# The half swap of a rotary embedding: from a TensorE permutation to two VectorE products over crossed halves

## The chip, the cores and the metric

One core of one Trainium2 chip runs the whole program in one launch. The metric is the device time of a launch in microseconds (us). TensorE (PE in the profile, PEld for its weight loads) multiplies matrices, VectorE (DVE) and ScalarE (ACT) do elementwise work, GpSimd (POOL) squares and adds a few tiles, SyncE (SP) issues the loads. The five engines run their own instruction queues in order and meet at semaphores. SBUF is the on-chip memory with 128 rows (partitions), PSUM the banks into which TensorE writes. Outcomes are told in three classes: faster or slower by over 0.3%, which is 5.8 us of the time before, and within 0.3%.

## The reference, cut to what matters

The input is `x` of 256 tokens by 1024 features. It goes through two blocks of two layers each. The first block (attention with three branches) is not touched. Each layer of the second block is a feed-forward part, a "mixer" part with three mixers side by side (retention, stick-breaking attention, a Mamba-2 state-space model), and another feed-forward part. Only retention is touched, and of it only the rotary embedding of q and k, with 4 heads of 128 features:

```python
def rope(x, pos):
    half = x.shape[-1] // 2
    inv_freq = ROPE_BASE ** (-jnp.arange(half, dtype=jnp.float32) / half)
    ang = pos[:, None] * inv_freq[None, :]
    cos = jnp.cos(ang)[None, :, None, :]
    sin = jnp.sin(ang)[None, :, None, :]
    x1 = x[..., :half].astype(jnp.float32)
    x2 = x[..., half:].astype(jnp.float32)
    return jnp.concatenate([x1 * cos - x2 * sin, x1 * sin + x2 * cos], axis=-1)

# in retention, for each of the 2 layers
    q = rope(q.reshape(B, S, H, Dh), pos)
    k = rope(k.reshape(B, S, H, Dh), pos) * (Dh ** -0.5)
```

Every result row is the row times cos, plus the row 64 places away times plus or minus sin.

## The kernel before, in words

**Layout.** Activations lie transposed: features in the 128 rows, the 256 tokens along the row. The retention's `r_q` and `r_k` are tiles of 128 rows by 4 heads by 256 tokens in fp32, so one head fills all 128 rows, and the two halves of the rotary embedding are rows 0 to 63 and rows 64 to 127.

**Order of the work.** A class `Order` writes out a list of steps by hand (`second_block`, `mixers`, from line 405). Every engine then walks the same list and issues what it has to do for each step; `twice` runs the walk once without issuing, to learn the semaphore values, and once for real. So the order within each engine's queue is the order of the list, and an engine that waits holds back all that follows in its queue.

**Weights.** For each weight panel SP loads 1 MB (`sync_load`, L1655), ScalarE rounds it to the high part (`scalar_prepare`, L928, a CAST), VectorE subtracts to get the low part (`vector_prepare`, L934), and TensorE multiplies in three products for each block (`parts`, L781 to L783). VectorE also computes the conditioning vectors from 1 MB loads (`vector_modulate`, L914).

**The mixers.** Stick-breaking and Mamba are chains of small steps; the big products (`dense`) for the other tiles are filled in between, by a `Filler` that a pipeline advances one bank at a time. The filler contains the rotations:

```python
            for product, rotated in ((r_k, "r_q"), (r_v, "r_k")):
                for i, _ in enumerate(product):
                    self.add("rotate", l, rotated, 2 * i)
                    yield
```

So behind each of the two banks of `r_k` two heads of `r_q` are rotated, and behind each bank of `r_v` two heads of `r_k`: 4 rotations in a layer, 8 in all. Beside them runs the Mamba pipeline: for each pair of heads VectorE makes logs of a map (L2536, L2538, L2539), ScalarE takes the exponential (L2082), VectorE multiplies (L2546, two instructions), TensorE multiplies with the map (L984, L985), VectorE gathers (L2330, L2335), GpSimd squares (L2572).

**A rotation before.** TensorE multiplies two heads (128 rows by 512 columns, fp32, which takes two matmul instructions) with a permutation matrix `swap64` into a PSUM bank of the ring `turned` (L1789 to L1793; the profile puts both instructions on L1792). VectorE (`vector_rotate`, L2515 to L2527) multiplies that bank by the sine table into `tmp` (L2522), multiplies the heads by the cosine table in place (L2525), waits for its own last result, and adds `tmp` (L2527). `tmp` is the first half of the tile `hidden`. The ring `turned` has two banks; stick-breaking (`stick_ring`, `stick_values_ring`), the token transposes of Mamba (`turn_x`, L1849 to L1853) and norms take turns in it. The results of the rotation are needed by `retain` (L1887 to L1891), at the end of the mixers.

**A near relative in the first block.** `vector_rope` (L1594 to L1606) rotates 32 rows, rows 64 to 95, in the same three steps (L1601 from PSUM, L1604, L1606), between instructions that work on all 128 rows.

**After the mixers' maps.** A norm follows: TensorE sums squares (L854), VectorE and ScalarE take the inverse root (L884 to L894, L903), TensorE spreads it (L867), VectorE scales (L2342), and ScalarE and VectorE split the result (L941, L945) ahead of `retain`'s map (L2352).

Of the kernel before, what the change touches and what calls it, by code (L numbers as in the profile page):

```python
# [20 lines left out]
ALU = mybir.AluOpType  # L21
# [3 lines left out]
P = 128  # L25
T = 256
# [47 lines left out]
def columns(sizes):  # L74
    at, out = 0, {}
    for name, n in sizes:
# [5 lines left out]
CONST_SIZES = {  # L82
    "both": [("ident", P), ("ones", P)],
    "first": [("swap16", 32), ("dist", TRI), ("causal", TRI), ("cos32", T), ("sin32", T)],
    "second": [("swap64", P), ("cos128", T), ("sin128", T), ("decay", RH * TRI), ("before", TRI),
               ("before_neg", TRI), ("upto_min", P), ("le", P), ("gt", P), ("neg_ge", P), ("neg_ones", P)]}
CONST_AT = {n: (group, at) for group, sizes in CONST_SIZES.items() for n, at in columns(sizes)[0].items()}
CONST_WIDTH = {n: w for sizes in CONST_SIZES.values() for n, w in sizes}
# [572 lines left out]
class Program:  # L661
# [1109 lines left out]
    def tensor_second(self):  # L1771
        pe, b = self.pe, self.b
        for what, *at in self.steps:
# [10 lines left out]
                self.tensor_pair(*at)  # L1784
            elif what == "pad":
                self.tensor_empty([self.pairs])
            elif what == "rotate":
                l, name, c = at
                bank = self.turned.take(("rotate", l, name, c))  # L1789
                pe.wait_ge(self.act_wrote, ("bank", (name, l, c // 2), 0))  # L1790
                pe.wait_ge(*self.turned.free(("rotate", l, name, c)))
                pe.do.matmul(bank[:, :], self.k("swap64"), b[name][:, c:c + 2, :], start=True, stop=True).then_inc(  # L1792
                    *self.filled.inc(("rotate", l, name, c)))  # L1793
            elif what == "stick":
                l, = at
                pe.wait_ge(self.constants_loaded, "second")
# [716 lines left out]
                                        ALU.mult).then_inc(*self.dve_wrote.inc(("da", l)))  # L2513

    def vector_rotate(self, l, name, c):  # L2515
        dve, both, bank = self.dve, self.b[name][:, c:c + 2, :], self.turned.tile(("rotate", l, name, c))
        table = lambda n: self.heads(self.k(n), 1).to_broadcast([P, 2, T])
        tmp = self.heads(self.b["tmp"], 2)
        dve.wait_ge(self.filled, ("rotate", l, name, c))
        if name == "r_k" or c:  # L2520
            dve.wait_ge(self.dve_wrote, ("rotated", l, name if c else "r_q", 0 if c else 2))
        dve.do.tensor_tensor(tmp, self.heads(bank[:, :], 2), table("sin128"), ALU.mult).then_inc(  # L2522
            *self.dve_wrote.inc(("rotate_sin", l, name, c)))
        self.turned.emptied(("rotate", l, name, c), self.dve_wrote, ("rotate_sin", l, name, c))
        dve.do.tensor_tensor(both, both, table("cos128"), ALU.mult).then_inc(*self.dve_wrote.inc())  # L2525
        dve.wait_ge(self.dve_wrote, LAST)
        dve.do.tensor_tensor(both, both, tmp, ALU.add).then_inc(*self.dve_wrote.inc(("rotated", l, name, c)))  # L2527
# [72 lines left out]
def constants():  # L2600

    f = np.float32
    c = {}
    i = np.arange(P)
    c["ident"] = np.eye(P, dtype=f)
    c["ones"] = np.ones((P, P), f)
    c["swap64"] = (i[:, None] == (i[None, :] + 64) % P).astype(f)
    s16 = np.zeros((P, 32), f)
    j = np.arange(32)
    s16[64 + (j + 16) % 32, j] = 1.0  # L2610
    c["swap16"] = s16

    def tri(fn):

        k = np.arange(T)
        return np.concatenate([fn(i[:, None], k[None, :P]), fn(P + i[:, None], k[None, :])], 1).astype(f)

    def tri_t(fn):

        t = np.arange(T)  # L2620
        return np.concatenate([fn(i[:, None], t[None, :]), fn(P + i[:, None], t[None, P:])], 1).astype(f)
    c["dist"] = tri(lambda q, k: np.where(k <= q, q - k, 1e33))
    c["causal"] = tri(lambda q, k: np.where(k <= q, 0.0, NEG))

    def rotary(base_row, rows, freqs):
        pos = np.arange(T, dtype=f)
        ang = (pos[:, None] * freqs[None, :]).astype(f)
        cos, sin = np.cos(ang).T, np.sin(ang).T
        cc, ss = np.zeros((P, T), f), np.zeros((P, T), f)
        cc[base_row:base_row + rows] = np.concatenate([cos, cos])  # L2630
        ss[base_row:base_row + rows] = np.concatenate([-sin, sin])
        return cc, ss
    fr = (f(10000.0) ** (-np.arange(0, ROPE, 2, dtype=f) / f(ROPE))).astype(f)
    c["cos32"], c["sin32"] = rotary(64, 32, fr)
    fr = (f(10000.0) ** (-np.arange(64, dtype=f) / f(64))).astype(f)
    c["cos128"], c["sin128"] = rotary(0, 128, fr)
    decay = []
    for h in range(RH):
        lg = math.log1p(-(2.0 ** (-5.0 - h)))
        decay.append(tri_t(lambda s, t: np.where(s // 64 <= t // 64, np.exp(lg * np.abs(t - s)), 0.0) * RD ** -0.5))  # L2640
    c["decay"] = np.concatenate(decay, 1)
    c["before"] = tri_t(lambda s, t: s < t)
    c["before_neg"] = tri_t(lambda s, t: np.where(s < t, 0.0, NEG))
    c["upto_min"] = np.where(i[:, None] <= i[None, :], 0.0, NEG).astype(f)
    c["le"] = (i[:, None] <= i[None, :]).astype(f)
    c["gt"] = (i[:, None] > i[None, :]).astype(f)
    c["neg_ge"] = -(i[:, None] >= i[None, :]).astype(f)
    c["neg_ones"] = -np.ones((P, P), f)
    return {f"constants_{group}": np.ascontiguousarray(np.concatenate([c[n] for n, _ in sizes], 1))
            for group, sizes in CONST_SIZES.items()}  # L2650
# [55 lines left out]
```

## Time and profile before

| | |
|---|---|
| median of 3 runs | 1920.81 us |
| the three runs | 1919.28, 1920.81, 1924.45 us |
| profiled execution, first to last instruction (span) | 1919.6 us |
| PE busy | 1839.1 us (96%) |
| PEld busy | 1774.3 us (92%) |
| DVE busy | 1327.5 us (69%) |
| ACT busy | 959.1 us (50%) |
| POOL busy | 61.7 us (3%) |
| mean granted TensorE clock | 0.976 of full |

For the profiled execution the span is the time that is shown; no separate device time stands beside it. The median of the runs is 1.2 us above the span, and the three runs lie 5.2 us apart.

How to read it: a matmul's end is modelled, so a "busy" PE includes overlap and is no proof that PE is the bound. What bounds a stretch is read from the chain that ended last: it is followed back from the last instruction to whatever released each step, or to the instruction before it on its engine. An instruction's duration is longer than the distance to the next start where two instructions overlap in the pipeline; in a queue that is never idle, it is the distance from start to start that costs time.

### The profile page before, as it was taken

How to read it: one execution, taken by the hardware profiler on the slowest of the kernel's cores; microseconds unless marked ns; L12 is line 12 of the kernel's file. 1: busy time of each engine (PE TensorE's matmuls, PEld its weight loads, DVE VectorE, ACT ScalarE, POOL GpSimd, SP SyncE). 2: the span in 40 equal slices, each digit the busy share in tenths (PEclk: the TensorE clock that was granted, in tenths of full speed). 3: DMA queues.
4: the chain of work that ended last, by engine and by line, in shares of the span. 5: the costliest groups of instructions: out<-in, count | busy, mean ns of one | idle time of the engine just before them, and what ended most of it. 6: DMA issues, size and time to landing. Idle time of an engine off the chain costs nothing.

```text
span 1919.6 us, 34151 instructions
## 1 busy us (share of the span) xinstructions
PE 1839.1 (96%) x15048; PEld 1774.3 (92%) x15048; DVE 1327.5 (69%) x1807; ACT 959.1 (50%) x1322; POOL 61.7 (3%) x76
## 2 busy tenths in 40 slices
PE   7999999899989997999999999999999999999998
PEld 7988989799879997999999899999999999899998
DVE  5667777766776777766676867666766676857664
ACT  5565555445645545544456345444544456345443
POOL 0000100000001001000000010001000000010000
PEclk9999999899999998999899999999999899999998
DMA  7445355473463563666456345666566456245662
GB/s 314 176 173 211 149 214 209 166 284 139 179 236 138 188 245 139 237 260 258 165 215 242 114 151 179 256 254 242 192 258 255 170 218 241 112 152 176 250 257 108
DMA packets 59283, 389.69 MB, mean 203 GB/s; under 512 B 6656, under 2 KB 9472, under 8 KB 15232
## 3 DMA queue, kind: packets, MB, share of 16 engines
q1 hardware_dynamic: 59136, 387.52, 53.5%
q8 instruction: 118, 1.93, 0.4%
q14 instruction: 29, 0.24, 0.0%
HBM read 386.45 MB, written 1.05 MB: 202 GB/s over the span
## 4 chain that ended last, share of the span: by engine, by line
PE 65%; DVE 22%; ACT 11%; issue 1%; DMA 1%; SPq 0%; DVEq 0%; ACTq 0%
PE banks L781 16%; PE banks L782 15%; PE banks L783 15%; DVE weights_split L934 9%; ACT weights_split L928 5%; PE bank L782 4%; PE bank L783 4%; PE bank L781 4%; DVE weights L914 1%; ACT map L1369 1%; DVE xbc L2388 1%; ACT map L1375 1%; DVE map_stat L1561 1%; DMA weights<-in_weights 1%; PE banks L984 1%
## 5 line engine op out<-in xcount | busy, mean ns | idle before, releaser
L934 DVE TENSOR_TENSOR weights_split<-weights,weights_split 128x2048 fp32r<-128x2048 f32 (+3 forms) x306 | 656.6, 2147 | 337.9 <-ACT weights_split L928 336.6
L928 ACT CAST weights_split<-weights 128x2048 fp32r<-128x2048 f32 (+3 forms) x306 | 542.4, 1776 | 96.4 <-PE bank L783 70.3
L781 PE MATMUL banks<-u,weights_split 128*128 128x256 f32 (+1 forms) x1648 | 463.0, 281 | 6.9 <-DVE weights_split L934 3.6
L782 PE MATMUL banks<-u,weights_split 128*128 128x256 f32 (+1 forms) x1648 | 458.8, 278 | 0.0
L783 PE MATMUL banks<-u,weights_split 128*128 128x256 f32 (+1 forms) x1648 | 458.5, 278 | 0.0
L781 PE MATMUL banks<-x,weights_split 128*128 128x256 f32 x1056 | 304.6, 288 | 28.4 <-DVE weights_split L934 10.0
L781 PEld LDWEIGHTS banks<-u,weights_split 128*128 128x128 f32 (+1 forms) x1648 | 310.4, 188 | 9.6 <-DVE weights_split L934 4.0
L782 PEld LDWEIGHTS banks<-u,weights_split 128*128 128x128 f32 (+1 forms) x1648 | 310.6, 188 | 0.4
L783 PEld LDWEIGHTS banks<-u,weights_split 128*128 128x128 f32 (+1 forms) x1648 | 310.6, 188 | 0.4
L782 PE MATMUL banks<-x,weights_split 128*128 128x256 f32 x1056 | 298.4, 283 | 0.0
L783 PE MATMUL banks<-x,weights_split 128*128 128x256 f32 x1056 | 298.1, 282 | 0.0
L781 PEld LDWEIGHTS banks<-x,weights_split 128*128 128x128 f32 x1056 | 203.2, 192 | 39.0 <-DVE weights_split L934 10.2
L914 DVE CUSTOM_DVE_ANT_0 weights<-weights,cond,small_parameters 128x1024 f32<-128x1024 f32 x160 | 204.6, 1279 | 3.2 <-DMA weights<-in_ada 2.5
L782 PEld LDWEIGHTS banks<-x,weights_split 128*128 128x128 f32 x1056 | 203.1, 192 | 0.3
L783 PEld LDWEIGHTS banks<-x,weights_split 128*128 128x128 f32 x1056 | 203.3, 193 | 0.0
L781 PE MATMUL bank<-y,weights_split 128*128 128x256 f32 x720 | 199.6, 277 | 0.0
L783 PE MATMUL bank<-y,weights_split 128*128 128x256 f32 x720 | 199.3, 277 | 0.0
L782 PE MATMUL bank<-y,weights_split 128*128 128x256 f32 x720 | 199.3, 277 | 0.0
L782 PEld LDWEIGHTS bank<-y,weights_split 128*128 128x128 f32 x720 | 135.2, 188 | 0.0
L781 PEld LDWEIGHTS bank<-y,weights_split 128*128 128x128 f32 x720 | 135.1, 188 | 0.0
L783 PEld LDWEIGHTS bank<-y,weights_split 128*128 128x128 f32 x720 | 135.1, 188 | 0.0
L781 PE MATMUL banks<-y,weights_split 128*128 128x256 f32 (+1 forms) x448 | 128.0, 286 | 0.9 <-DVE y L945 0.7
(339 smaller groups left out, 3023.8 us busy)
## 6 DMA issues: line engine op xcount, KB each, us to landing
weights<-in_weights SPq DMA_DIRECT2D x262, 1024.0 KB, 6.4
weights<-in_ada SPq DMA_DIRECT2D x80, 1024.0 KB, 4.8
weights<-in_weights SPq DMA_DIRECT2D x36, 512.0 KB, 5.0
weights<-in_weights SPq DMA_DIRECT2D x4, 576.0 KB, 6.2
constants_second<-in_constants_second SPq DMA_DIRECT2D x1, 1792.0 KB, 10.0
weights<-in_weights SPq DMA_DIRECT2D x2, 640.0 KB, 7.4
h<-in_x SPq DMA_DIRECT2D x2, 512.0 KB, 5.2
out<-xbc SPq DMA_DIRECT2D x4, 256.0 KB, 2.2
```

What stands on the lines that cost most here:

```text
L781: pe.matmul(out, left[0], right[0], start=start, stop=False, **more)
L782: pe.matmul(out, left[0], right[1], start=False, stop=False, **more)
L783: return pe.matmul(out, left[1], right[0], start=False, stop=stop, **more)
L914: dve.do.tensor_tensor_reduce(rows, rows, self.cond[:, :], 1.0, bias, ALU.mult, ALU.add, self.mods[:, col:col + 1]).then_inc(*self.dve_wro ...
L928: act.do.copy(split[:, 0, 0:n], raw[:, 0:n]).then_inc(*self.act_wrote.inc(("weights", key)))
L934: dve.do.tensor_tensor(split[:, 1, 0:n], raw[:, 0:n], split[:, 0, 0:n].bitcast(F32), ALU.subtract).then_inc(*self.dve_wrote.inc(("weights" ...
L984: pe.do.matmul(out, v[:, 0, cols], weights[:, 0:T], start=True, stop=False)
L1369: act.do.activation(probs[:, lo:hi], probs[:, lo:hi], ACT.Exp, bias=st[:, i:i + 1], accum_out=st[:, 2 + i:3 + i]).then_inc(*self.act_wrote ...
L1375: act.do.activation(probs[:, lo:hi], probs[:, lo:hi], ACT.Copy, scale=st[:, 4 + i:5 + i]).then_inc(*self.act_wrote.inc(*[("normalised" if ...
L1561: dve.do.tensor_reduce(st[:, i:i + 1], probs[:, lo:hi], AX.X, ALU.max, negate=True).then_inc(*self.dve_wrote.inc(("maxima", name)))
L2388: dve.do.scalar_tensor_tensor(dst[:, c, :], src[:, c, i:i + T], tap(i), dst[:, c, :], ALU.mult, ALU.add).then_inc(*self.dve_wrote.inc(*[(" ...
```

## The change

The permutation matrix and the TensorE step go. VectorE's sine product becomes two products of 64 rows each, that read the heads directly: rows 64 to 127 times the table into rows 0 to 63 of `tmp`, and rows 0 to 63 into rows 64 to 127. So that both inputs of each product start at the same row, the sine table is stored with its halves exchanged. The first product waits for ScalarE's copy of the heads in place of the TensorE result, and a wait of VectorE for its own last result is added ahead of the cosine product, which overwrites what the sine products read. The ring `turned` is no longer taken by rotations, and the table of constants is 128 columns (64 KB) smaller.

```diff
@@ CONST_SIZES
-    "second": [("swap64", P), ("cos128", T), ("sin128", T), ("decay", RH * TRI), ("before", TRI),
+    "second": [("cos128", T), ("sin128", T), ("decay", RH * TRI), ("before", TRI),
@@ tensor_second
-            elif what == "rotate":
-                l, name, c = at
-                bank = self.turned.take(("rotate", l, name, c))
-                pe.wait_ge(self.act_wrote, ("bank", (name, l, c // 2), 0))
-                pe.wait_ge(*self.turned.free(("rotate", l, name, c)))
-                pe.do.matmul(bank[:, :], self.k("swap64"), b[name][:, c:c + 2, :], start=True, stop=True).then_inc(
-                    *self.filled.inc(("rotate", l, name, c)))
@@ vector_rotate
-        dve, both, bank = self.dve, self.b[name][:, c:c + 2, :], self.turned.tile(("rotate", l, name, c))
+        dve, both = self.dve, self.b[name][:, c:c + 2, :]
         table = lambda n: self.heads(self.k(n), 1).to_broadcast([P, 2, T])
+        sin, halves = table("sin128"), (slice(0, 64), slice(64, P))
         tmp = self.heads(self.b["tmp"], 2)
-        dve.wait_ge(self.filled, ("rotate", l, name, c))
+        dve.wait_ge(self.act_wrote, ("bank", (name, l, c // 2), 0))
         if name == "r_k" or c:
             dve.wait_ge(self.dve_wrote, ("rotated", l, name if c else "r_q", 0 if c else 2))
-        dve.do.tensor_tensor(tmp, self.heads(bank[:, :], 2), table("sin128"), ALU.mult).then_inc(
-            *self.dve_wrote.inc(("rotate_sin", l, name, c)))
-        self.turned.emptied(("rotate", l, name, c), self.dve_wrote, ("rotate_sin", l, name, c))
+        for rows, other in zip(halves, halves[::-1]):
+            dve.do.tensor_tensor(tmp[rows], both[other], sin[other], ALU.mult).then_inc(*self.dve_wrote.inc())
+        dve.wait_ge(self.dve_wrote, LAST)
         dve.do.tensor_tensor(both, both, table("cos128"), ALU.mult).then_inc(*self.dve_wrote.inc())
         dve.wait_ge(self.dve_wrote, LAST)
         dve.do.tensor_tensor(both, both, tmp, ALU.add).then_inc(*self.dve_wrote.inc(("rotated", l, name, c)))
@@ constants
-    c["swap64"] = (i[:, None] == (i[None, :] + 64) % P).astype(f)
...
-    c["cos128"], c["sin128"] = rotary(0, 128, fr)
+    c["cos128"], sin128 = rotary(0, 128, fr)
+    c["sin128"] = np.roll(sin128, 64, 0)
```

## Rows read from the trace of the kernel before

**Rows 1.** The page, part 1 (busy) and part 4 (chain that ended last).

```profile
PE 1839.1 (96%) x15048; PEld 1774.3 (92%) x15048; DVE 1327.5 (69%) x1807; ACT 959.1 (50%) x1322; POOL 61.7 (3%) x76
...
PE 65%; DVE 22%; ACT 11%; issue 1%; DMA 1%; SPq 0%; DVEq 0%; ACTq 0%
```

**Rows 2.** The chain in order of time, layer 0: start us, length us, what.

```profile
1046.61 2.29 DVE weights_split L934
1048.90 0.60 DVE hidden L2522
1049.50 0.61 DVE r_q L2525
1050.13 0.69 DVE r_q L2527
...
1054.17 0.64 PE bank L1869 x4
...
1062.50 0.60 DVE hidden L2522
...
1100.71 1.24 PE bank L867 x4
...
1106.48 0.70 PE banks L984 x2
```

**Rows 3.** The chain of layer 1: first and last of its four rotations.

```profile
1625.57 0.60 DVE hidden L2522
...
1660.02 0.60 DVE hidden L2522
```

**Rows 4.** Line L1792, and TensorE's timeline at the first swap.

```profile
L1792 PE MATMUL bank<-r_q,constants_second x8: 590/592/593, 1046.6 to 1637.8; 128*128 128x512 f32 x8
...
1046.57 1.02 PE L1792 MATMUL bank<-r_q,constants_second 128*128 128x512 f32 x2
1047.43 0.59 PE L984 MATMUL banks<-weights_t,s_v 128*128 128x256 f32 x2
```

**Rows 5.** VectorE's timeline at a layer-0 rotation: start, duration, instruction, [idle before <-releaser].

```profile
1070.65 2.29 DVE L934 TENSOR_TENSOR weights_split<-weights,weights_split 128x2048 fp32r<-128x2048 f32 x1
1072.85 0.68 DVE L2522 TENSOR_TENSOR hidden<-bank,constants_second 128x512 f32<-128x512 f32 x1
1073.45 0.68 DVE L2525 TENSOR_TENSOR r_k<-r_k,constants_second 128x512 f32<-128x512 f32 x1
1074.17 0.69 DVE L2527 TENSOR_TENSOR r_k<-r_k,hidden 128x512 f32<-128x512 f32 x1
1074.78 0.47 DVE L2330 SCALAR_TENSOR_TENSOR xbc_in<-xbc,small_parameters,banks 128x256 f32<-128x256 f32 x1
```

**Rows 6.** VectorE's timeline in the first block, around instructions on rows 64 to 95.

```profile
193.03 0.69 DVE L1606 TENSOR_TENSOR b_q<-b_q,tmp 32x512 f32<-32x512 f32 x1
193.75 2.29 DVE L934 TENSOR_TENSOR weights_split<-weights,weights_split 128x2048 fp32r<-128x2048 f32 x1
196.07 0.69 DVE L1601 TENSOR_TENSOR tmp<-bank,constants_first 32x512 f32<-32x512 f32 x1
196.68 0.67 DVE L1604 TENSOR_TENSOR b_q<-b_q,constants_first 32x512 f32<-32x512 f32 x1
```

**Rows 7.** TensorE's timeline, layer 0: its waits for VectorE late in the mixers.

```profile
1080.00 0.65 PE L984 MATMUL banks<-weights_t,xbc_in 128*64 128x256 f32 x2 [0.63 <-DVE weights_t L2546]
...
1090.42 0.65 PE L984 MATMUL banks<-weights_t,xbc_in 128*64 128x256 f32 x2 [1.19 <-DVE weights_t L2546]
...
1100.71 1.22 PE L867 MATMUL bank<-constants,statistics 128*128 128x128 f32 x4 [1.89 <-DVE statistics L894]
```

**Rows 8.** Windows of 0.5 us: length, PE, PEld, DVE, ACT, POOL busy, clock, DMA share, GB/s.

```profile
1099.50:1100.00 0.50, 0.00 (x0) 0.00 (x0) 0.23 (x3) 0.20 (x1) 0.00 (x0) 1.00 0.00 0
1100.00:1100.50 0.50, 0.00 (x0) 0.00 (x0) 0.40 (x4) 0.00 (x0) 0.00 (x0) 0.71 0.00 0
1100.50:1101.00 0.50, 0.29 (x1) 0.30 (x2) 0.50 (x2) 0.00 (x0) 0.00 (x0) 0.50 0.00 0
...
1103.50:1104.00 0.50, 0.50 (x6) 0.50 (x6) 0.12 (x1) 0.35 (x1) 0.00 (x0) 0.88 0.58 213
```

## The prediction

> **What bounds the kernel now.** I read the page first. TensorE is busy 96% of the span, and one would guess that any matmul taken away is time won [rows 1]. But the same page says that the chain which ended last runs on TensorE for 65% only, with 22% on VectorE and 11% on ScalarE [rows 1]. So the question is which of these holds the stretches with the rotations. The chain in order of time answers it: at each rotation looked at it goes through VectorE's own instructions, the low part of a weight panel, then the three of the rotation, in both layers [rows 2, 3]. No swap matmul (L1792) is on it. It comes to TensorE once in between, for transposes and small products up to L1869, and goes back to VectorE; it leaves VectorE for good only at L984, at 1106.48 us [rows 2].
>
> VectorE's timeline says the same: there is no idle time ahead of L2522, so it never waited for the swapped bank [rows 5]. TensorE is the one that waits here: 0.63 us, 1.19 us and 1.89 us for VectorE in the late part of the same stage [rows 7]. A TensorE that is done earlier only waits longer.
>
> **Removed: eight swaps on TensorE.** Each is two matmul instructions. Their recorded 0.59 us each overlap; what they cost is the distance to the next matmul, 1047.43 - 1046.57 = 0.86 us [rows 4]. Eight of them are 6.9 us of TensorE time. I cost this at nothing: the cover is VectorE's chain, which TensorE waits for anyway. If the cover were gone it would be worth the whole 6.9 us. At the first rotation of a layer the stick-breaking products stand right behind the swap and come 0.86 us earlier, but their reader is VectorE, which does the rotation before it reads them. The removed turns in the PSUM ring are an even number between the same holders, one of them ahead of the stick-breaking values; with two banks the transposes still wait for VectorE's reads of the values, which follow the rotation.
>
> **Added: a second sine product and a wait on VectorE.** A half product has 64 rows but all 512 columns. The nearest rows are the 32-row products of the first block, which take 0.67 and 0.69 us for 512 columns [rows 6], against 0.68 us for 128 rows [rows 5]: rows are free, columns cost. So each half costs what the whole one did, whether from PSUM or SBUF (0.68 us for both L2522 and L2525 [rows 5]).
>
> What counts is start to start. Before [rows 5]: panel to sine 2.20 us, sine to cosine 0.60 us with nothing to wait for, cosine to add 0.72 us with a wait for VectorE's own result, add to the next 0.61 us. Together 4.13 us. A wait for the own last result thus costs 0.11 us, the overlap of two neighbours.
>
> The halves change the rows they start at: the first reads from row 64 behind a panel that started at row 0, the second reads from 0 and writes from 64. What that does is seen in the first block. From the add on rows 64 to 95 to the panel on rows 0 to 127 it is 193.75 - 193.03 = 0.72 us, where the add of [rows 5] needs 0.61 us to its follower; from a panel to a product on rows 64 to 95 it is 196.07 - 193.75 = 2.32 us, against 2.20 us [rows 6, 5]. Between two products that both work from row 64 it is 0.61 us [rows 6]. So a change of the starting rows costs about 0.11 us, as a wait does: the next one doesn't start until the last has ended.
>
> After, by these rows: panel to first half 2.32, first to second half 0.72, second half to cosine 0.72 (the added wait), cosine to add 0.72, add to the next 0.61; 5.09 us. Of the 0.96 us more, 0.60 us are the second product and 0.36 us three lost overlaps; with the chain's values (0.60, 0.71) it is 0.93 us, which I take. Eight rotations: **7.4 us**. Bounds: 0.71 us each, 5.7 us in all, if the changed rows cost nothing; 0.96 us each, 7.7 us, if the rounding is against it. That writing across the halves costs nothing by itself is not shown by a row of before; both bounds assume it, and one more 0.1 us in each half would make it 9.0 us.
>
> The Trainium skill (VectorE: DVE Perf Modes, section on two Vector instructions with no wait between them) says that an instruction whose inputs or output start in another group of 32 rows than the last ones is held until all earlier ones have finished. By that rule both halves are held, and the trace agrees with its 0.72 and 2.32 us in [rows 6]; without it the sum would be the lower bound.
>
> **Who waits for the longer rotation.** Queued behind it on VectorE are the reads of the stick-breaking values (first rotation) and the gathering and the logs of Mamba's maps (the others), for which ScalarE's exponentials and through them the next panel's CAST wait. All of these are on the chain, one behind the other, so nothing soaks the delay up before L984 at 1106.48 us. Three things could still give time back, and I count none: the loads (the chain has 1% of DMA on it [rows 1], and none in the mixers that I found), TensorE's 1.89 us of idle time ahead of L867, which is itself a wait for VectorE and moves with it [rows 7], and the 64 KB less of constants, loaded long before.
>
> **Sum.** The span is 1919.6 us; 1919.6 + 7.4 = 1927.0 us. The median of the runs lies 1.2 us higher, which gives **1928.2 us**, +0.39%. That is slower by over 0.3%, which is about what a measurement of this kernel can tell from no change, but not by much.
>
> **The rivals.**
>
> *Only the product counts, the changed rows don't.* 0.60 + 0.11 = 0.71 us each, 5.7 us, 1926.5 us, right on the border. Against it speak the two distances in [rows 6]; for it, that these are of 32-row instructions beside PSUM reads. Chance 0.13.
>
> *The clock falls earlier.* TensorE loses the 0.86 us and VectorE takes 0.93 us more, so the idle time of TensorE in each turn of the pipeline grows by up to 1.8 us, on top of 0.63 and 1.19 us [rows 7]. The granted clock fell from 1.00 to 0.50 (2.4 to 1.2 GHz) at 1100.2 us while TensorE waited for L894, and came back at 1103.6 us [rows 8]. A further fall of that length costs 1.7 us of TensorE's work, of which slack covers some; I price it at 1 us a layer, 2 us in all, 1930.2 us; two falls a layer would make it 1932.2 us. The Trainium skill (TensorE: Matmul & The Clock Gate, Part 1) has the same direction, that an idle TensorE is given half its clock. Chance 0.10.
>
> *The clock gives some back.* L867 runs at the half clock on the chain, 1.24 us for four small matmuls where four of the same shape at full clock (L1869) take 0.64 us [rows 2]. The fall there depends on when the pause comes. If in both layers it moves off the chain, up to 1.7 us each come back: 7.4 - 3.4 = 4.0 us, 1924.8 us, within 0.3%. Falls elsewhere behind the mixers can shift the same way; the three runs before are 5.2 us apart without any change. Chance 0.13.
>
> *TensorE is the bound after all (faster).* If VectorE had really waited for the swapped bank, or the stage ended with TensorE's queue, the 0.86 us of each swap would come off: 1920.8 - 6.9 = 1913.9 us. The place that decides is the idle time ahead of L2522; from 0.93 us of waiting there on, the change would win. The rows show none [rows 5]. Chance 0.02.
>
> **How the numbers follow.** My forecast has the remaining 0.62. The range 1924.6 to 1932.4 us holds it with its bounds, the border case, the clock's falls to either side, and half of what runs differ by. Slower by over 0.3% (above 1926.6 us): nine tenths of the forecast (0.56), a half of the border case (0.06), the further falls (0.10): 0.72. Faster: 0.02. Within 0.3%: the rest, 0.26.
>
> **What would show it.** No L1792. Two products of 64x512 in each rotation of about 0.68 us; the second starting 0.71 to 0.72 us behind the first, and the first 2.3 us behind the panel. VectorE busy up by 8 x 0.68 = 5.5 us, TensorE down. From the end of the panel ahead of the first rotation to L984 each layer longer by 3.7 us, so the spans from L2522 to L984 tell which case it is. It is wrong if the halves start 0.60 us apart (the border case), if they last other than 0.68 us (a price of crossing), or if the mixers get longer by less than the sum of the rotations (something soaks it up, and the wait ahead of L867 or L984 would have shrunk).

## The result, and the profile after

The changed kernel is slower: 1930.41 us median of 17 runs (1926.33 to 1935.67) against 1922.87 us of the kernel before beside it (17 runs, 1918.35 to 1930.57). The ratio is 1.0043, 95% interval 1.0034 to 1.0052, which is 8.3 us (6.5 to 10.0) of 1921 us. By the classes it is slower by over 0.3% (5.8 us). The forecast was 7.4 us and 1928.2 us, inside a range of 1924.6 to 1932.4 us.

The page of the changed kernel, parts 1 and 4, beside [rows 1]:

```profile
PE 1842.0 (95%) x15032; PEld 1781.2 (92%) x15032; DVE 1334.4 (69%) x1815; ACT 960.3 (50%) x1322; POOL 62.0 (3%) x76
...
PE 67%; DVE 21%; ACT 10%; issue 1%; DMA 0%; SPq 0%; DVEq 0%; ACTq 0%
```

TensorE has 16 instructions less and yet a larger busy time (1842.0 against 1839.1 us), and its mean granted clock is 0.971 in place of 0.976. That is the first sign that it ran somewhere at a lower clock than before. VectorE has 8 instructions and 6.9 us more.

One rotation on VectorE's timeline, the fourth of layer 0, where [rows 5] has the third; the third of the changed kernel has the same distances (start, duration, instruction; a row "x2" holds both halves):

```profile
1086.81 2.29 DVE L934 TENSOR_TENSOR weights_split<-weights,weights_split 128x2048 fp32r<-128x2048 f32 x1
1089.13 1.40 DVE L2517 TENSOR_TENSOR hidden<-r_k,constants_second 64x512 f32<-64x512 f32 x2
1090.57 0.69 DVE L2519 TENSOR_TENSOR r_k<-r_k,constants_second 128x512 f32<-128x512 f32 x1
1091.29 0.69 DVE L2521 TENSOR_TENSOR r_k<-r_k,hidden 128x512 f32<-128x512 f32 x1
1091.90 0.47 DVE L2323 SCALAR_TENSOR_TENSOR xbc_in<-xbc,small_parameters,banks 128x256 f32<-128x256 f32 x1
```

From the panel to the first half it is 2.32 us, to the cosine product 1.44 us (two starts), to the add 0.72 us, to the next instruction 0.61 us: 5.09 us in place of 4.13 us in [rows 5], 0.96 us more. There is no idle time ahead of a half.

The chain of waits in layer 0 from the first rotation on, beside [rows 2]:

```profile
1053.37 0.68 DVE y L945 x2
1054.05 0.04 issue
1054.09 1.92 PE bank L1846 x8
1056.01 0.85 PE bank L1854 x2
1056.86 0.43 PE bank L1855 x2
1057.29 0.65 PE bank L1854 x2
...
1058.16 0.46 PE bank L1862 x4
```

And the windows of the same moment (length, PE, PEld, DVE, ACT, POOL busy, granted clock, DMA share, GB/s):

```profile
1053.50:1054.00 0.50, 0.00 (x0) 0.00 (x0) 0.50 (x3) 0.00 (x0) 0.00 (x0) 1.00 1.02 426
1054.00:1054.50 0.50, 0.41 (x2) 0.41 (x3) 0.50 (x3) 0.00 (x0) 0.00 (x0) 0.69 0.85 360
1055.50:1056.00 0.50, 0.50 (x4) 0.50 (x3) 0.00 (x0) 0.28 (x1) 0.00 (x0) 0.50 0.93 393
1057.50:1058.00 0.50, 0.50 (x5) 0.46 (x3) 0.00 (x0) 0.31 (x1) 0.00 (x0) 0.90 0.00 0
```

This is the part that the sum didn't have. Counted from the start of VectorE's panel, TensorE starts its stick-breaking products 0.87 us sooner and has ended them 1.13 us sooner, and VectorE's rotation is 0.96 us longer, so TensorE waits 2.60 us in place of 0.50 us. The granted clock falls to 0.50 at 1054.2 us, just when the transposes have begun, and they and the small products behind them lie on the chain. VectorE waits 3.86 us for them ahead of the first Mamba log, where it waited 2.60 us before:

```profile
1058.65 0.35 DVE L2530 SCALAR_TENSOR_TENSOR work<-bank,cum,constants_second 128x128 f32<-128x128 f32 x1 [3.86 <-PE bank L1862]
```

One stretch serves to compare all kernels below. It goes from VectorE's first masking of stick-breaking (ahead of the panel in front of the first rotation) to the first retain map (L2352, in the changed kernel L2345). In the kernel before it takes 63.61 us in layer 0 and 63.60 us in layer 1; in the changed kernel 68.54 and 68.53 us, 4.93 us more in each. Four rotations are 4 x 0.96 = 3.84 us; the longer wait ahead of the first log is 1.26 us; 0.17 us come back in the stretch, behind the last norm. Two layers give 9.9 us, and the runs show 8.3 us. The rest of the span, outside these stretches, is 0.5 us shorter in this pair of profiles.

### The profile page after: what moved, and what is told of

Its sections match the earlier page's. It is cut to its first block, busy times and chain, and to the rows that moved or that the text cites. A ratio compares the mean times of both kernels' runs of the same rounds, so it can differ in the third digit from the quotient of the medians.

```text
span 1929.0 us, 34127 instructions
## 1 busy us (share of the span) xinstructions
PE 1842.0 (95%) x15032; PEld 1781.2 (92%) x15032; DVE 1334.4 (69%) x1815; ACT 960.3 (50%) x1322; POOL 62.0 (3%) x76
## 4 chain that ended last, share of the span: by engine, by line
PE 67%; DVE 21%; ACT 10%; issue 1%; DMA 0%; SPq 0%; DVEq 0%; ACTq 0%
PE banks L781 17%; PE banks L782 16%; PE banks L783 16%; DVE weights_split L934 8%; ACT weights_split L928 5%; PE bank L781 4%; PE bank L783 4%; PE bank L782 4%; DVE weights L914 1%; ACT map L1369 1%; DVE xbc L2381 1%; ACT map L1375 1%; DVE map_stat L1561 1%; PE bank L854 1%; PE banks L984 1%
## 5 line engine op out<-in xcount | busy, mean ns | idle before, releaser
L914 DVE CUSTOM_DVE_ANT_0 weights<-weights,cond,small_parameters 128x1024 f32<-128x1024 f32 x160 | 204.7, 1280 | 1.6 <-DMA weights<-in_ada 0.9
```

The source lines that it names most:

```text
L914: dve.do.tensor_tensor_reduce(rows, rows, self.cond[:, :], 1.0, bias, ALU.mult, ALU.add, self.mods[:, col:col + 1]).then_inc(*self.dve_wro ...
```

## The experiments

Times over the kernel before are the ratio less one, times 1921 us, with the interval. Stretches are those of layer 0 and layer 1, each less that of the kernel before.

| kernel | over the kernel before, us | stretch, us |
|---|---|---|
| changed kernel | 8.3 (6.5 to 10.0) | +4.93, +4.93 |
| changed kernel again | 8.6 (5.6 to 11.5) | +4.93, +4.93 |
| swap kept, unread | 9.6 (5.8 to 13.3) | +4.13, +4.15 |
| gap filled | 6.7 (4.4 to 9.0) | +3.85, +3.88 |
| swap away, one product | 0.8 (-1.2 to 2.9) | +1.82, +1.71 |
| sine on GpSimd | 2.5 (0.2 to 4.6) | +0.58, +1.85 |
| halves not crossed | one run, 1928.27 us | +4.25, +4.63 |
| late rotations, changed form | 9.0 (5.8 to 12.3) | see there |
| late rotations, form of before | 1.0 (-1.5 to 3.3) | see there |
| r_q in the waits, changed form | -0.6 (-2.5 to 1.3) | see there |
| r_q in the waits, form of before | 0.2 (-2.1 to 2.3) | see there |
| each form in its place | -6.0 (-8.3 to -3.7) | see there |

### The swap kept on TensorE, unread

```diff
+            elif what == "rotate":
+                bank = self.turned.take(("rotate", l, name, c))
...
+                pe.do.matmul(bank[:, :], self.k("ident"), b[name][:, c:c + 2, :], start=True, stop=True)...
@@ vector_rotate, ahead of the cosine product
+        dve.wait_ge(self.filled, ("rotate", l, name, c))
```

> The changed kernel with a TensorE matmul of 128x512 kept at each rotation, which VectorE waits for but doesn't read. Theory (the 8.2 us of the changed kernel are 7.4 us of longer rotations on VectorE, plus a clock fall ahead of Mamba's transposes, less what other falls give back): TensorE's wait of 2.6 us ahead of the first transposes (L1846 in the changed kernel) shrinks by about 0.9 us to 1.7 us, the granted clock stays at 1.00 there, the transposes take 1.3 us in place of 1.9 us, and the stretch from the add of a layer's first rotation to the first Mamba log is 1.3 us shorter a layer; 5.5 to 7.5 us over the kernel before. Rival (the swaps on TensorE are free and so is the clock): the same as the changed kernel, 8.2 us over the kernel before. Rival (the removed swaps won something): slower than the changed kernel, by up to 6.9 us.

TensorE's timeline at the first transposes:

```profile
1047.35 0.59 PE L984 MATMUL banks<-weights_t,s_v 128*128 128x256 f32 x2
...
1052.51 1.32 PE L1854 MATMUL bank<-constants,xbc 128*128 128x128 f32 x8 [1.80 <-DVE y L945]
```

The mechanism is as the theory had it: the wait is 1.80 us, the transposes take 1.32 us, the clock stays at 1.00 between 1050.5 and 1056.0 us, and VectorE's wait ahead of the log is 2.60 us again. The stretch is 0.8 us shorter than in the changed kernel, not 1.3 us: the second wait in each rotation costs 0.07 us (from the first half to the cosine product 1.51 us, not 1.44 us), and 0.2 us that came back in the changed kernel don't come back here. The total doesn't show the gain: 9.6 us, where 5.5 to 7.5 us were expected, with an interval that holds both theories. If the removed swaps had won their 6.9 us, this kernel would be at 15.2 us, above its interval, and its stretches would be longer than the changed kernel's; they are shorter.

### TensorE's wait filled with unread matmuls

```diff
@@ turn_x
+                if t == 0:
+                    idle = self.spare_bank.tiles[0]
+                    for _ in range(2):
+                        pe.do.matmul(idle[:, :], self.k("ident"), b["s_q"][:, 0:2, :], start=True, stop=True)
```

> The changed kernel with two unread fp32 matmuls of 128x512 (1.7 us together) in each layer, put into TensorE's wait ahead of Mamba's first transposes. Theory (clock): the granted clock doesn't fall there, the stretch to the first Mamba log is 1.3 us shorter a layer; 5.5 to 7.5 us over the kernel before. If the clock falls anyway, or falls later at a place on the chain, the same 8.2 us as the changed kernel. Rival (the 3.9 us that VectorE waits for TensorE ahead of the first log have another cause, such as the transposes waiting longer for banks): no shorter, and up to 1.7 us a layer longer.

```profile
1052.83 1.96 PE L1845 MATMUL banks<-squares,constants 128*128 128x512 f32 x4
1055.56 1.32 PE L1850 MATMUL bank<-constants,xbc 128*128 128x128 f32 x8 [0.77 <-DVE y L945]
```

The clock is 1.00 from 1052 to 1060 us, VectorE waits 2.59 us for the first log, and the stretch is 3.85 and 3.88 us longer than before, which is four times 0.96 us and nothing else. So the clock's part is separated from the rotations' part: adding two useless matmuls to TensorE (1.96 us in its timeline) makes each of these stretches 1.07 us shorter. The total of 6.7 us lies where the theory put it, but its interval overlaps the changed kernel's.

### The swap away alone, one product

```diff
@@ vector_rotate of the kernel before; the TensorE step is gone
-        dve.do.tensor_tensor(tmp, self.heads(bank[:, :], 2), table("sin128"), ALU.mult)...
+        dve.do.tensor_tensor(tmp, both, table("sin128"), ALU.mult)...
+        dve.wait_ge(self.dve_wrote, LAST)
```

> The kernel before with the TensorE swap taken away alone: VectorE multiplies the heads, rows not exchanged, by the sine table in one product of 128x512 (this leaves the exchange of the halves out), and waits for its own result ahead of the cosine product. Theory: the swap is worth nothing; the rotation costs only the added wait, 8 times 0.11 us, 0.9 us over the kernel before, plus up to 1.3 us a layer where the clock falls in the longer wait of TensorE: 0.9 to 3.5 us over it. Rival (TensorE is the bound and its time is won): 5 to 6 us under the kernel before.

0.8 us (-1.2 to 2.9): eight swaps, 6.9 us of TensorE time, are worth nothing. The stretch grows by 1.82 and 1.71 us: 4 x 0.12 us for the added waits, and the clock again:

```profile
1052.60 1.72 PE L1846 MATMUL bank<-constants,xbc 128*128 128x128 f32 x8 [1.76 <-DVE y L945]
...
1057.38 0.35 DVE L2529 SCALAR_TENSOR_TENSOR work<-bank,cum,constants_second 128x128 f32<-128x128 f32 x1 [4.08 <-PE bank L1862]
```

The fall came behind a wait of 1.76 us here and not behind 1.80 us in the kernel with the swap kept. The length of a wait alone doesn't decide it. The fall came at 1053.4 us, 0.8 us after the wait had ended.

### Both sine products on GpSimd

```diff
@@ gpsimd_second
+            elif what == "rotate":
...
+                for rows, other in zip(halves, halves[::-1]):
+                    pool.wait_ge(self.pool_wrote, LAST)
+                    pool.do.tensor_tensor(tmp[rows], both[other], sin[other], ALU.mult)...
@@ vector_rotate
+        dve.wait_ge(self.pool_wrote, ("rotate_sin", l, name, c))
```

> The changed kernel with both sine products on GpSimd, which is busy 3% of the time, so that VectorE does the cosine product and the add. If GpSimd is done before VectorE gets there and doesn't slow it: VectorE's rotation is 0.60 us shorter than in the kernel before, 4.8 us under it. Against it: a 128x256 square takes GpSimd some 0.6 us, so two products of 64x512 some 2.5 us, and the one panel of VectorE that overlaps a square in the kernel before takes 2.69 us in place of 2.29 us. If GpSimd's work slows VectorE's beside it by the same 0.4 us for each square's length, 1.6 us a rotation come on top: 8 us over the kernel before.

GpSimd's and VectorE's timelines behind the second rotation:

```profile
1068.88 2.73 POOL L2567 TENSOR_TENSOR hidden<-r_k,constants_second 64x512 f32<-64x512 f32 x2
```

```profile
1069.41 2.34 DVE L2534 SCALAR_TENSOR_TENSOR weights_t<-work,dt,keep_then_cb 128x256 f32<-128x256 f32 x2 [0.59 <-ACT work L2075]
...
1073.13 0.75 DVE L2534 SCALAR_TENSOR_TENSOR weights_t<-work,dt,keep_then_cb 128x256 f32<-128x256 f32 x2 [0.59 <-ACT work L2075]
```

GpSimd is in time and VectorE never waits for it, but VectorE's two map products, which read two tiles from SBUF each, take 2.34 us beside it, and 0.75 us without it: 1.6 us lost for 0.60 us saved. This happens behind the second and the third of a layer's four rotations. From the second to the third rotation it is 11.4 us from cosine product to cosine product, against 10.4 us before. The total is 2.5 us over the kernel before: better than 8, worse than none. The loss is as large as I had feared for a rotation, but it comes behind two of four and falls on other instructions than the panel's.

Layer 1 loses 1.27 us more than layer 0, and that is the clock again (a row of TensorE's timeline and one of VectorE's):

```profile
1630.84 1.32 PE L1846 MATMUL bank<-constants,xbc 128*128 128x128 f32 x8 [1.18 <-DVE y L945]
...
1635.38 0.35 DVE L2524 SCALAR_TENSOR_TENSOR work<-bank,cum,constants_second 128x128 f32<-128x128 f32 x1 [3.85 <-PE bank L1862]
```

The granted clock falls to 0.50 at 1632.4 us, behind a wait of 1.18 us that had ended 1.5 us before, and VectorE waits 3.85 us for the log. In layer 0 TensorE waits 1.23 us at the same place, the clock stays at 1.00, and VectorE waits 2.59 us.

### The halves not crossed

```diff
-            dve.do.tensor_tensor(tmp[rows], both[other], sin[other], ALU.mult)...
+            dve.do.tensor_tensor(tmp[rows], both[rows], sin[rows], ALU.mult)...
```

> The changed kernel with halves that stay on their own rows: rows 0 to 63 into rows 0 to 63 of tmp, rows 64 to 127 into 64 to 127 (this leaves the exchange of the halves out). Theory (a change of the starting rows takes away the overlap of two neighbours, about 0.11 us; crossing by itself is free): each half lasts 0.68 to 0.69 us as in the changed kernel; the first starts 2.20 us behind the panel (2.32 us in the changed kernel), since both work from row 0; the second still 0.72 us behind the first. Rival (writing to other rows than were read is what costs): 0.60 us from the first to the second half, and shorter halves.

```profile
1046.62 2.29 DVE L934 TENSOR_TENSOR weights_split<-weights,weights_split 128x2048 fp32r<-128x2048 f32 x1 [1.19 <-ACT weights_split L928]
1048.82 1.40 DVE L2517 TENSOR_TENSOR hidden<-r_q,constants_second 64x512 f32<-64x512 f32 x2
1050.26 0.69 DVE L2519 TENSOR_TENSOR r_q<-r_q,constants_second 128x512 f32<-128x512 f32 x1
```

The first half now starts 2.20 us behind the panel, the pair takes 1.44 us as before, and the halves last 683 ns in the median against 686 ns crossed. Writing to other rows than were read is free; starting at other rows than the instruction before costs 0.12 us. What I had taken from rows of 32-row instructions holds for 64 rows. The total is a single run, so these readings rest on its trace alone.

### The changed kernel again

> The changed kernel once more, beside the next two. 6.5 to 10 us over the kernel before. If the clock fall ahead of the first transposes belongs to it, its profile shows the granted clock at 0.50 behind TensorE's wait of 2.6 us and VectorE waiting 3.9 us ahead of the first log in both layers again. If the fall depends on the moment at which the wait comes, it can be missing in one profile or layer; the stretch is then 1.3 us shorter there.

8.6 us (5.6 to 11.5). VectorE waits 3.9 us ahead of the first log in both layers, and the stretches are 68.54 and 68.53 us, as in the first profile to the hundredth. In these two profiles, four stretches, the fall belongs to the changed kernel.

### Two of four rotations moved behind the retain scores

```diff
@@ mixers; both forms
+            if i < 2:
+                self.add("rotate", l, ("r_q", "r_k")[i], 2)
@@ retain waits for heads i // 2 * 2 alone
```

> The changed kernel with the rotations of heads 2 and 3 (two of four in a layer) moved from Mamba's pipeline behind retain 0 and retain 1, where the chain lies on TensorE; retain 0 and 1 wait for heads 0 and 1 alone. Theory (a rotation costs its whole VectorE time, 2.9 us, where VectorE holds the chain, and nothing where TensorE holds it): two rotations a layer come off, 4 x 2.9 = 11.6 us under the changed kernel, 3 to 4 us under the kernel before. If retain 2 has to wait for VectorE after all, up to 3 us a layer come back: level with the changed kernel less 5 us. Rival (where the rotations stand doesn't matter): the same as the changed kernel.

> The kernel before with the same two rotations moved (their swaps go to the ring of retain's scores). Theory: 4 x 1.93 = 7.7 us come off VectorE's part of the chain, and 4 x 0.86 = 3.4 us of swaps come on, since the swaps are now on TensorE's part of it: 4.3 us under the kernel before, about level with late_after. So the swap that was worth nothing in its old place costs its 0.86 us here. Rival (swaps are free anywhere): 7.7 us under it.

With this edit the rotations of heads 0 and 1 stand one bank later too, behind the second bank of `r_k` and of `r_v`; in the form of before the two moved swaps of a layer take banks from the ring `scores`.

Both expectations were wrong. In the changed form it is 9.0 us, no better than the changed kernel; in the form of before 1.0 us. VectorE's and TensorE's timelines of the late rotations in the changed form:

```profile
1104.11 0.55 DVE L2348 TENSOR_TENSOR weights_t<-bank,constants_second 128x384 f32<-128x384 f32 x1
1104.69 1.40 DVE L2520 TENSOR_TENSOR hidden<-r_q,constants_second 64x512 f32<-64x512 f32 x2
...
1107.93 2.29 DVE L937 TENSOR_TENSOR weights_split<-weights,weights_split 128x2048 fp32r<-128x2048 f32 x1
1110.13 0.55 DVE L2348 TENSOR_TENSOR weights_t<-bank,constants_second 128x384 f32<-128x384 f32 x1
```

```profile
1110.83 0.67 PE L987 MATMUL banks<-weights_t,r_v 128*128 128x256 f32 x2 [1.80 <-DVE weights_t L2348]
...
1113.91 1.17 PE L1886 MATMUL bank<-r_q,r_k 128*128 128x256 f32 x2 [2.19 <-DVE r_k L2524]
```

From the first to the second retain map it is 6.0 us, where the kernel before needs 2.9 us. "The chain lies on TensorE there" was read from the rows behind 1107 us, but in the kernel before TensorE had waited 0.29 us for the first map, so VectorE was just behind it:

```profile
1106.48 0.70 PE L984 MATMUL banks<-weights_t,r_v 128*128 128x256 f32 x2 [0.29 <-DVE weights_t L2352]
```

A rotation put ahead of the next panel and the next map takes the chain back: TensorE waits 1.80 and 2.19 us. In the form of before the second rotation waits 0.22 us for its swap, too. The time was not off the chain, the chain moved.

### The rotations of r_q moved into VectorE's waits

```diff
@@ mixers; both forms; the rotations of r_k stay
+        self.add("rotate", l, "r_q", 0)
         for i in range(SBH):
             self.add("stick_logs", l, i)
...
             self.add("state_products", l, g)
+        self.add("rotate", l, "r_q", 2)
```

> The changed kernel with its two rotations of r_q in a layer moved into waits of VectorE that other engines set: heads 0 and 1 ahead of the stick-breaking logs (2.9 us of waiting for ScalarE), heads 2 and 3 ahead of the first Mamba log (2.6 us of waiting for TensorE). Theory: a rotation of VectorE alone takes 4 x 0.72 = 2.9 us; heads 0 and 1 start 0.6 us after the copy that begins in that wait and end 1.0 us too late, heads 2 and 3 0.3 us too late; so 5.8 - 1.3 = 4.5 us a layer come off, and 1.3 us more because TensorE's wait ahead of the first transposes, and with it the clock fall, goes away: 5.8 us a layer, 11.6 us under the changed kernel and about 3 us under the kernel before. Rival (the wait that is filled is not idle time on the chain but moves elsewhere, as in late_after): level with the changed kernel.

> The kernel before with the same two rotations moved, each with its TensorE swap right ahead of it. Theory: 2 x 1.93 = 3.9 us a layer come off VectorE's part; but the waits are set by TensorE or begin with the copy that the swap needs too, so the swaps of 0.86 us now stand on the chain: heads 2 and 3 cost 0.9 us, heads 0 and 1 end 1.6 us too late. 1.4 us a layer come off, 2.8 us under the kernel before, about level with gap_after or 1 us above it. Rival (the swaps stay free): 6 us or more under the kernel before.

In the form of before the two moved swaps take their banks from the rings `values` and `scores` in place of `turned`.

The changed form: -0.6 us (-2.5 to 1.3) to the kernel before, some 9 us under the changed kernel. From the panel ahead of the stick-breaking logs to the first retain map the kernel before takes 76.51 us (1029.37 to 1105.88), the changed kernel 81.45 us (1030.94 to 1112.39), and this one 75.75 us (1033.94 to 1109.69): 5.7 us come off in layer 0, 5.8 us were expected. (In layer 1 it is 76.54 us, 4.9 us off.) Its second rotation of r_q stands in what was TensorE's turn:

```profile
1055.85 1.40 DVE L2520 TENSOR_TENSOR hidden<-r_q,constants_second 64x512 f32<-64x512 f32 x2
...
1058.62 0.35 DVE L2533 SCALAR_TENSOR_TENSOR work<-bank,cum,constants_second 128x128 f32<-128x128 f32 x1
```

VectorE now doesn't wait at all ahead of the log. My 3 us under the kernel before came from taking 11.6 us off the 8.2 us of the runs, in place of the 9.9 us of the two stretches; by the stretches it should be 1.7 us, which the interval holds, and by what came off in the two layers it is 0.7 us. In the form of before it is 0.2 us (-2.1 to 2.3), and VectorE waits for the swap:

```profile
1057.02 0.69 DVE L2527 TENSOR_TENSOR hidden<-bank,constants_second 128x512 f32<-128x512 f32 x1 [3.01 <-PE bank L1796]
```

From the same panel to the first retain map it is 77.01 us in both layers (1031.06 to 1108.07), 0.5 us longer than before: the same move that wins in the changed form doesn't win here. I had expected 1.4 us a layer to come off.

### Each form in its place

The rotations of r_q in the changed form and in the waits; those of r_k as in the kernel before. The exchanged sine table is the negative of the plain one, so the r_q rotations use the plain table and subtract.

```diff
+        if name == "r_k":
+            dve.do.tensor_tensor(tmp, self.heads(bank[:, :], 2), table("sin128"), ALU.mult)...
+        else:
+            for rows, other in zip(halves, halves[::-1]):
+                dve.do.tensor_tensor(tmp[rows], both[other], table("sin128")[other], ALU.mult)...
...
+        dve.do.tensor_tensor(both, both, tmp, ALU.add if name == "r_k" else ALU.subtract)...
```

> The kernel before with each form of the rotation where it is cheap: r_q as in gap_after (the changed form without TensorE, in VectorE's waits ahead of the stick-breaking logs and of the first Mamba log), r_k as before (TensorE's swap beside VectorE's chain). By the rows of gap_after and of the kernel before: the two rotations of r_q cost 0.94 us and 0.3 us on the chain in place of 2 x 1.93 us, those of r_k what they did; 2.6 us a layer or 5.2 us under the kernel before, ratio 0.997. The stretch from the panel ahead of the stick-breaking logs to the first retain map is 76.5 us in the kernel before, 75.8 us in gap_after and should be 73.9 us here. Rival (rest of the program gives it back through the clock, as the totals of gap_after and the kernel with one product differ by 1 to 3 us from what their stretches say): 1 to 3 us under the kernel before.

1916.04 us against 1921.03 us beside it, ratio 0.9969 (0.9957 to 0.9981), 6.0 us (3.7 to 8.3) under the kernel before. Panel, waited-for rotation, and the end of the long stretch:

```profile
1030.95 2.29 DVE L937 TENSOR_TENSOR weights_split<-weights,weights_split 128x2048 fp32r<-128x2048 f32 x1 [2.21 <-ACT weights_split L931]
1034.36 1.40 DVE L2532 TENSOR_TENSOR hidden<-r_q,constants_second 64x512 f32<-64x512 f32 x2 [1.11 <-ACT r_q L957]
...
1104.72 0.55 DVE L2355 TENSOR_TENSOR weights_t<-bank,constants_second 128x384 f32<-128x384 f32 x1
```

1104.72 - 1030.95 = 73.77 us, and 73.79 us in layer 1, against 76.51 us: 2.7 us a layer, where 2.6 us were forecast.

## Why the prediction was right, point by point

**The bound.** TensorE's swaps are off the chain: shown by the kernel with the swap away and one product, 0.8 us slower, not 6.9 us faster. The rival that TensorE is the bound falls. That the chain comes to TensorE between the rotations, for the transposes, was read rightly too, but the sum drew nothing from it: there TensorE's speed counts.

**The added product.** Each half was to last as long as a whole product: 0.69 us measured, 0.68 us said. The distances were to be 2.32, 0.72, 0.72, 0.72 and 0.61 us, and each of them is. I then took 0.93 us from the chain's rounder values in place of my 0.96 us from the starts; 0.96 us was right, which makes 7.7 us of it.

**The changed rows.** The border case falls: the first half starts 2.32 us behind the panel when it reads from row 64, and 2.20 us when it stays on rows 0 to 63. The added cost of writing across, the open end of 9.0 us, is nil: 686 ns crossed, 683 ns not. The Trainium skill's rule of the held instruction (VectorE: DVE Perf Modes, section on two Vector instructions with no wait between them) is borne out in both respects: where the group of 32 rows at which they start changes, the instruction is held (2.32 us), and where it stays, the overlap stays (2.20 us). VectorE's busy time grew by 6.9 us and not by the forecast 5.5 us, because a lost overlap lengthens the busy time too: the overlapped part had counted once for two instructions.

**Who waits.** That nothing soaks the delay up in the mixers held; it was even added to. The layers' mixers were to be longer by 3.7 us each; they are by 4.93 us. The step that was incomplete is the pricing of TensorE's part at nothing. I had looked for what TensorE's shorter queue could win, and treated its longer waits only in the rival of the clock, with the place wrong: I put the further fall late in the pipeline, ahead of L984, where slack would cover some of it. There is such a fall there (the clock's mean is 0.75 between 1080 and 1090 us in the changed kernel), and no wait on the chain that I found behind it. The one that costs is at the first transposes, behind TensorE's wait of 2.60 us, where all that TensorE does is on the chain: 1.26 us a layer, 2.5 us in all, near the 2 us that the rival was given, with a chance of 0.10. The rival that the clock gives some back has its share as well: L867 takes 0.71 us in the changed kernel, 1.24 us in [rows 2], but only 0.20 us of that reach the first retain map, since VectorE is busy with conditioning vectors (L914) until 1108.48 us. The half clock then falls on the products behind L867, and by the chain it is 5.8 us from the last statistics to L984 in both. TensorE's busy time was to go down and went up by 2.9 us.

So what was right was the sum of the rotations: 7.7 us. The clock adds 2.5 us in the mixers, 0.3 us come back there, and 2.1 us come back behind them, as the next paragraph shows; together 7.8 us. That 7.4 us lies so near the measured 8.3 us is in part luck: what the clock takes in the mixers and what comes back, both at nothing in the sum, nearly cancel.

**Why the stretches say more than the runs.** The stretches say 9.9 us and the runs 8.3 (6.5 to 10.0); for the kernel with one product 3.5 us and 0.8 (-1.2 to 2.9). The rest lies in work that no edit touches. ScalarE's timeline in a feed-forward part between the mixers of the two layers, first in the kernel before, then in the changed one:

```profile
1334.57 1.89 ACT L928 CAST weights_split<-weights 128x2048 fp32r<-128x2048 f32 x1
...
1343.12 0.37 ACT L2162 COPY factors<-bank 128x256 f32<-128x256 f32 x1 [4.89 <-PE bank L867]
...
1341.19 1.90 ACT L928 CAST weights_split<-weights 128x2048 fp32r<-128x2048 f32 x1
...
1348.23 0.37 ACT L2155 COPY factors<-bank 128x256 f32<-128x256 f32 x1 [3.37 <-PE bank L867]
```

From the start of the CAST to the start of the copy it is 8.55 us before and 7.04 us after: 1.5 us less. TensorE waits 1.43 us for a panel there in both kernels; behind that wait the granted clock falls in the kernel before and stays in the changed one:

```profile
1340.00:1342.50 2.50, 2.50 (x14) 2.50 (x13) 1.22 (x1) 0.00 (x0) 0.00 (x0) 0.50 1.07 374
...
1346.60:1349.10 2.50, 2.50 (x23) 2.50 (x22) 1.71 (x2) 0.87 (x2) 0.00 (x0) 1.00 1.15 397
```

Of the 13 profiles four have this fall (the kernel before, both late kernels, and r_q in the waits in the changed form), and the other nine are 1.5 us shorter there. Counted from the panel ahead of the stick-breaking logs of layer 0 to the end of the span, the two profiles of the changed kernel are 7.8 and 7.7 us longer than that of the kernel before, and the kernel with one product is 1.6 us longer; so 2.1 us and 1.9 us of their stretches come back behind the mixers, and what is left lies within the intervals of the runs. Ahead of that panel, where the instructions are the same, the 13 profiles spread from 1029.30 to 1033.94 us, which is why a single span can't settle such a difference.

**What stays open.** It is not settled what decides whether a fall comes: behind the same wait of 1.43 us, and behind waits of 1.18 and 1.23 us, it came in one kernel or layer and not in the other.

## What to carry to other kernels

A product that an engine busy for 96% of the span does beside another engine's chain is free, and taking it away gives nothing; it can even cost time, where the longer wait that it leaves brings a lower clock. What replaces it costs its full start-to-start distance on the engine that holds the chain, lost overlaps included. The same replacement can win where its engine waits for others, so price each form by the place and mix them: here each form in its place is 6.0 us better than one form everywhere. Before calling a place free, see how far behind the other engine is there: a wait of 0.29 us is no room for a rotation of 2.9 us.

## What the runs showed of the hardware that I had not expected

Less work on TensorE lowered its clock at a place on the chain: the wait ahead of the transposes grew from 0.50 to 2.60 us, the granted clock fell from 1.00 to 0.50, and eight transposes took 1.92 us in place of 1.32 us. Two unread matmuls of 128x512 in that wait brought back the full clock and 1.07 us a layer. Waits of 1.76 us and 1.18 us had the fall, waits of 1.80 us and 1.23 us had not, and a wait of 1.43 us at one and the same place had it in four profiles of 13. A fall of the clock on the chain is thus not a property of a kernel's wait alone, and a change in one part can give or take 1.5 us in a part that it doesn't touch.

VectorE's instructions slow down beside GpSimd according to what they read: two scalar_tensor_tensor products of 128x256 from SBUF took 2.34 us beside GpSimd's products and 0.75 us without, while four tensor_tensor instructions (L945) that read one input from PSUM and one from SBUF took 0.42 us each beside them, as in the kernel before. The Trainium skill describes a second read path of SBUF that VectorE shares with GpSimd (VectorE: DVE Perf Modes, section on two Vector instructions with no wait between them); the row fits it, though no run here tried it by itself.
